# Linear attention two quarter blocks later, selection in three places, third blocks in banks of their own

## The diff under test

The third block (b = 2) of the recurrence goes into B[7], that of the last stage into B[5]; neither waits for a bank, and the readers of the block (ScalarE) follow. In the last stage everything of the linear attention behind the decayed keys (transposes, scores, states, outputs, sums, gates) stands two steps later on TensorE, ScalarE and VectorE; the decays and the decayed keys stay. The three calls of select, at step TOP_AT + 32 before, stand at TOP_AT + 32, + 33 and + 35, and the pool differences at + 36 instead of + 35. TOP_AT is 31, GLA_AT is (40, 56), DSA_AT is 68.

```diff
--- before.py
+++ after.py
@@ -1409,6 +1409,14 @@
 
 
 
+        def hgrn_bank(b):
+
+            return B[7] if b == 2 else B[b % 2]
+
+        def second_bank(b):
+
+            return B[5] if b == 2 else B[b % 2]
+
         def product_quarter(pe, n, bank, part, waits=None):
 
             for k in (2 * part, 2 * part + 1):
@@ -1510,12 +1518,12 @@
 
             for s in range(4 * len(HORDER)):
                 b, part = divmod(s, 4)
-                if part == 0 and b >= 2:
+                if part == 0 and b > 2:
                     bank_free(b)
                 if s == 0:
                     product_pair(pe, 4, B)
                 elif b >= 2:
-                    product_quarter(pe, n0 + b, B[b % 2], part)
+                    product_quarter(pe, n0 + b, hgrn_bank(b), part)
                 h, i = core_at(s)
                 if h is not None:
                     core(h, i)
@@ -1554,7 +1562,7 @@
                 act.wait_ge(used, n0 + b + 1)
                 if j:
                     act.wait_ge(vt_ps, j)
-                line(a.activation(hvT[:, :], B[b % 2][:, :], ACT.Copy), v_copied)
+                line(a.activation(hvT[:, :], hgrn_bank(b)[:, :], ACT.Copy), v_copied)
 
             def value_turned(h):
                 act.wait_ge(vt_ps, h + 1)
@@ -2015,9 +2023,9 @@
                 if s == 0:
                     product_pair(pe, 6, B)
                 elif 2 <= b < len(SECOND):
-                    if part == 0:
+                    if part == 0 and b > 2:
                         pe.wait_ge(epi_free, b - 1)
-                    product_quarter(pe, n0 + b, B[b % 2], part)
+                    product_quarter(pe, n0 + b, second_bank(b), part)
                 if s - LAST in OUT_AT:
                     out_part(pe, *OUT_AT[s - LAST])
                 if s == 10:
@@ -2032,16 +2040,16 @@
                     pool_mix(1)
                 for t in range(2):
                     at = s - GLA_AT[t]
-                    if at == 3:
+                    if at == 5:
                         keys_turn(t)
-                    elif at in (4, 7):
-                        gla_scores(2 * t + (at == 7))
-                    elif at == 5:
+                    elif at in (6, 9):
+                        gla_scores(2 * t + (at == 9))
+                    elif at == 7:
                         state_in(t)
-                    elif at in (9, 12):
-                        gla_out(2 * t + (at == 12))
                     elif at in (11, 14):
-                        gla_sum(2 * t + (at == 14))
+                        gla_out(2 * t + (at == 14))
+                    elif at in (13, 16):
+                        gla_sum(2 * t + (at == 16))
                 if s >= DSA_AT and (s - DSA_AT) % 2 == 0:
                     u = (s - DSA_AT) // 2
                     if u == 3:
@@ -2080,7 +2088,7 @@
                 if kind == "pgate" and t == 0:
                     act.wait_ge(ix_m, 1)
                 dst = z[kind][:, :] if kind == "qi" else z[kind][:, t, :]
-                line(s_.activation(dst, B[b % 2][:, :], ACT.Copy), epi_free)
+                line(s_.activation(dst, second_bank(b)[:, :], ACT.Copy), epi_free)
 
             def value_out(kind, t):
                 act.wait_ge(vt_ps, turned_at((kind, t)))
@@ -2192,14 +2200,14 @@
                     at = s - GLA_AT[t]
                     if at == 0:
                         decays(t)
-                    elif at == 4:
+                    elif at == 6:
                         keys_out(t)
-                    elif at in (5, 8):
-                        gla_scores(2 * t + (at == 8))
-                    elif at in (10, 13):
-                        gla_out(2 * t + (at == 13))
+                    elif at in (7, 10):
+                        gla_scores(2 * t + (at == 10))
                     elif at in (12, 15):
-                        gla_scale(2 * t + (at == 15))
+                        gla_out(2 * t + (at == 15))
+                    elif at in (14, 17):
+                        gla_scale(2 * t + (at == 17))
                 if s >= DSA_AT and (s - DSA_AT) % 2 == 0:
                     step((s - DSA_AT) // 2)
                 if s == LAST:
@@ -2387,10 +2395,10 @@
                     at = s - GLA_AT[t]
                     if at == 2:
                         decayed(t)
-                    elif at == 6:
+                    elif at == 8:
                         states(t)
-                    elif at in (13, 16):
-                        head_gated(2 * t + (at == 16))
+                    elif at in (15, 18):
+                        head_gated(2 * t + (at == 18))
                 r, odd = divmod(s - TOP_AT, 2)
                 if s == TOP_AT + 20:
                     dve.wait_ge(ix_k, line.value(ix_k))
@@ -2402,9 +2410,12 @@
                 if s == TOP_AT + 32:
                     dve.wait_ge(pl_o, 1)
                     line(v_.memset(chosen(0), 0.0))
-                    for i in range(1, TT):
-                        select(i)
+                    select(1)
+                if s == TOP_AT + 33:
+                    select(2)
                 if s == TOP_AT + 35:
+                    select(3)
+                if s == TOP_AT + 36:
                     pool_diff(1)
                 if s >= DSA_AT and (s - DSA_AT) % 2 == 0:
                     step((s - DSA_AT) // 2)
```

## What the kernel has to compute

```python
def hgrn2(h, w_in, w_o, out_gain, lb):          # gated recurrence, 8 heads of 128
    q, f, i, g = jnp.split(h @ w_in, [F, 2 * F, 2 * F + D_MODEL], axis=-1)
    log_forget = jnp.logaddexp(jnp.log(lb32), jnp.log1p(-lb32) + jax.nn.log_sigmoid(f32))
    k = (1.0 - lb32) * jax.nn.sigmoid(-f32)
    ...
    o = rms_norm(o, out_gain.reshape(H, dv)) * jax.nn.silu(g.astype(jnp.float32)).reshape(B, S, H, dv)
    return o.reshape(B, S, D_MODEL).astype(h.dtype) @ w_o

def gla_mixer(q, k, v, glog):                   # linear attention, 4 heads, chunks of 64
    b = jnp.cumsum(gf, axis=2)
    b_last = b[:, :, -1:]
    qe = qf * jnp.exp(b) * (dk ** -0.5)
    ke = kf * jnp.exp(-b)
    kd = kf * jnp.exp(b_last - b)               # the decayed keys
    A = jnp.einsum('bnihd,bnjhd->bnhij', qe, ke)
    A = jnp.where(tril, A, 0.0)
    o_intra = jnp.einsum('bnhij,bnjhv->bnihv', A, vf)
    U = jnp.einsum('bnjhd,bnjhv->bnhdv', kd, vf)
    decay = jnp.exp(b_last[:, :, 0])
    def step(S, inp):
        dec, u = inp
        return dec[..., None] * S + u, S
    _, S_prev = lax.scan(step, S0, (jnp.moveaxis(decay, 1, 0), jnp.moveaxis(U, 1, 0)))
    ...
    o_inter = jnp.einsum('bnihd,bnhdv->bnihv', qe, S_prev)
    return (o_intra + o_inter).reshape(B, T, H, dv)

def dsa_mixer(q, k, v, q_idx, k_idx, w_idx, rel_bias):   # attention over the best 128 keys of each row
    ...
        score = jnp.einsum('bqhs,bqh->bqs', s, wb.astype(jnp.float32) * (IDX_HEADS ** -0.5))
        score = jnp.where(visible[None], score, -jnp.inf)
        _, idx = lax.top_k(score, topk)
    ...

def second_block(x, norm_g, w_in, ...):
        h = rmsnorm(x, norm_g[l])
        p = jnp.einsum('btd,dc->btc', h, w_in[l])
        (gq, gk, gv, gz, ggate, dq, dk, dv, dgate, qi, ki, wi, pu, pgate) = split_cols(p)
        ...
        y_gla = o_gla * jax.nn.silu(ggate)
        y_dsa = o_dsa * jax.nn.silu(dgate)
        y_pool = pool_mixer(pu, pool_w[l], pool_scale[l]) * jax.nn.silu(pgate)
        y = jnp.concatenate([y_gla, y_dsa, y_pool], axis=-1)
        x = x + jnp.einsum('btc,cd->btd', y, w_out[l])
    return rmsnorm(x, final_norm_g)
```

## The kernel as it stood

| | us |
|---|---|
| median of 3 runs | 2460.03 (2458.93 to 2464.72) |
| profiled execution, own time | 2467.28 |
| its span | 2465.7 |
| TensorE (PE) busy in the span | 2406.0 (98%) |
| TensorE weight loads (PEld) | 1917.9 (78%) |
| VectorE (DVE) | 1280.3 (52%) |
| ScalarE (ACT) | 860.1 (35%) |
| GpSimd (POOL) | 182.2 (7%) |

### Its profile

The page is one execution under the profiler, slowest core; times in us unless marked ns, Lnnn a source line. Parts: engine busy times, 40 slices in busy tenths (PEclk is TensorE's granted clock), DMA queues, the critical chain, the costliest instruction groups (busy, mean ns, idle before and its releaser), DMA issues.

```text
span 2465.7 us, 30380 instructions
## 1 busy us (share of the span) xinstructions
PE 2406.0 (98%) x11030; PEld 1917.9 (78%) x11030; DVE 1280.3 (52%) x1975; ACT 860.1 (35%) x1320; POOL 182.2 (7%) x315
## 2 busy tenths in 40 slices
PE   7999999999899999999999999999999999999998
PEld 4888887776688888888888878888888888766666
DVE  5886334555578873343333355555533333578444
ACT  3222223566442232233222243334422222343343
POOL 1212000000001110000000023330000000100000
PEclk9999999999999999999999999999999999999999
DMA  7899333212148873223333222213233333321211
GB/s 269 268 288 285 108 94 96 75 55 60 52 152 288 285 234 106 84 85 94 94 107 99 86 68 59 60 52 86 86 94 102 94 112 93 73 73 43 65 51 52
DMA packets 420385, 285.27 MB, mean 116 GB/s; under 512 B 22690, under 2 KB 397788, under 8 KB 420304
## 3 DMA queue, kind: packets, MB, share of 16 engines
q1 hardware_dynamic: 397888, 207.64, 29.0%
q0 software_dynamic: 20896, 73.80, 8.9%
q10 hardware_dynamic: 1520, 2.77, 0.3%
HBM read 281.85 MB, written 6.72 MB: 117 GB/s over the span
## 4 chain that ended last, share of the span: by engine, by line
PE 91%; DVE 4%; DMA 1%; ACT 1%; SPq 1%; issue 1%; POOL 0%; ACTq 0%; DVEq 0%; POOLq 0%
PE bank L659 13%; PE bank L661 13%; PE bank L660 13%; PE bank L827 7%; PE bank L829 7%; PE bank L828 6%; PE bank L1420 4%; PE bank L1422 4%; PE bank L1421 4%; PE bank L1447 2%; PE bank L1074 2%; PE bank L694 1%; PE bank L696 1%; PE bank L695 1%; PE bank L1100 1%; PE bank L674 1%
## 5 line engine op out<-in xcount | busy, mean ns | idle before, releaser
L617 DVE TENSOR_TENSOR w_lo<-raw,w_hi 128x1024 fp32r<-128x1024 f32 (+1 forms) x333 | 435.7, 1308 | 433.6 <-ACT w_hi L599 428.9
L599 ACT ACTIVATE w_hi<-raw 128x1024 fp32r<-128x1024 f32 (+1 forms) x333 | 371.8, 1116 | 482.2 <-PE bank L661 242.9
L659 PE MATMUL bank<-h_hi,w_hi 128*128 128x512 f32 x1344 | 523.1, 389 | 2.6 <-DVE w_lo L617 2.6
L660 PE MATMUL bank<-h_lo,w_hi 128*128 128x512 f32 x1344 | 522.8, 389 | 0.0
L661 PE MATMUL bank<-h_hi,w_lo 128*128 128x512 f32 x1344 | 522.8, 389 | 0.0
L659 PEld LDWEIGHTS bank<-h_hi,w_hi 128*128 128x128 f32 x1344 | 252.2, 188 | 55.6 <-DVE w_lo L617 3.5
L661 PEld LDWEIGHTS bank<-h_hi,w_lo 128*128 128x128 f32 x1344 | 252.3, 188 | 52.7
L660 PEld LDWEIGHTS bank<-h_lo,w_hi 128*128 128x128 f32 x1344 | 252.3, 188 | 52.3
L827 PE MATMUL bank<-g_hi,w_hi 128*128 128x512 f32 x704 | 277.8, 395 | 0.0
L829 PE MATMUL bank<-g_hi,w_lo 128*128 128x512 f32 x704 | 276.0, 392 | 0.0
L828 PE MATMUL bank<-g_lo,w_hi 128*128 128x512 f32 x704 | 273.2, 388 | 0.0
(11 more groups left out here) (394 smaller groups left out, 3070.8 us busy)
## 6 DMA issues: line engine op xcount, KB each, us to landing
raw<-in_ffn_w_in SPq DMA_DIRECT2D x176, 512.0 KB, 3.8
ada<-in_ada_w POOLq DMA_DIRECT2D x128, 512.0 KB, 5.2
raw<-in_ffn_w_down SPq DMA_DIRECT2D x64, 704.0 KB, 4.5
raw<-in_hgrn_w_in SPq DMA_DIRECT2D x32, 512.0 KB, 4.0
raw<-in_attn_w_qkv SPq DMA_DIRECT2D x24, 512.0 KB, 3.7
raw<-in_w_in SPq DMA_DIRECT2D x22, 512.0 KB, 3.7
ada_first<-in_ada_w SPq DMA_DIRECT2D x16, 512.0 KB, 10.9
bias_scratch<-bias_lines POOLq DMA_DIRECT2D x14, 320.0 KB, 9.2
```

Of the source, the lines that this page charges most:

```text
L599: line(nc.scalar.activation(w_hi[:, n % 2, 0:k * P], raw[:, n % 4, 0:k * P], ACT.Copy), hi_ready)
L617: line(nc.vector.tensor_tensor(w_lo[:, n % 2, 0:k * P], raw[:, n % 4, 0:k * P], w_hi[:, n % 2, 0:k * P].bitcast(F32), ALU.subtract), lo_ready)
L659: nc.tensor.matmul(out_ap, wh, xh, start=(k == 0), stop=False)
L660: nc.tensor.matmul(out_ap, wh, xl, start=False, stop=False)
```

## Expected

The prediction took TensorE to bound the kernel, with VectorE as full where selection runs. Openings of 3 and 1 us plus 9 us in linear attention and selection summed to 13 us, so 2447 us, range 2440 to 2457.

## Timing with the edit

New time over old: 0.9977, so close to no change.

| | before | after |
|---|---|---|
| median, us | 2462.93 (20 runs) | 2457.48 (20 runs) |
| lowest to highest | 2458.93 to 2467.58 | 2452.68 to 2464.51 |
| profiled span, us | 2465.7 | 2456.0 |
| TensorE busy | 2406.0 | 2400.0 |
| mean granted clock | 0.987 | 0.989 |

The ratio is 0.9977, with a 95% interval of 0.9970 to 0.9984: 5.5 us faster by the medians, where 13 were forecast. The kernel before was measured again beside it and came to 2462.93 us in place of the 2460.03 of its first three runs.

A forecast was written before the change was run, and what follows sets the result against it.

The forecast's parts named there:

- First opening: Recurrence: an own bank removes the third block's 4.33 us wait, 2 us of waiting come back; gain about 3 us.
- Second opening: Opening of the last stage: 1.0 us of waiting for the first eviction goes.
- The key wait and the wait for split weights: Linear attention and selection: quarter blocks cover most of 6.3 us key-transpose waits; split, waiting 3.4 us, moves ahead of third selection.
- With residual waits of 1 to 2 us ... I count 9 us of the 21: Linear attention and selection: 9 us won of some 21, as VectorE has only some 5 us of idle time.
- the 21 us: Linear attention and selection: TensorE's waits for keys and split weights plus the low clock behind both long waits, some 21 us.
- The way to slower: VectorE's backlog returns as three long waits with clock drops, 30 us replacing 21, giving 2468 us; chance of slower 0.05.
- VectorE's limit: Last stage: VectorE's selection work sets the pace; freeing ScalarE's eviction leaves time within 2 us, ratio 0.997 to 0.9985.

## Afterwards

### Why the forecast of 13 us met 5.5 us

The main cause: moving the linear attention two steps later put ScalarE's copy and square of its third output behind, in ScalarE's list, the eviction of the first value block of the selected attention. That eviction waits for the pool differences, which VectorE does after the whole selection. In the changed kernel's trace TensorE waited 6.6 us for the square, and its clock was at the lower level behind the wait. With that one eviction freed of its wait the changed kernel takes 2447.39 us, ratio 0.9933 (0.9918 to 0.9948) to the kernel before, where the change as made has 0.9977. (This run and those below were timed beside the kernel before at 2463.86 us.)

*First opening, in the recurrence, forecast 3 us: right.* It was said that the third block loses its wait of 4.33 us for a bank and that some 2 us come back before the fourth, whose weights come from a chain the change leaves alone. The fourth block waits 2.38 us, and the recurrence as a whole comes out 3.5 us shorter in the two profiled executions.

*Second opening, in the last stage, forecast 1 us: right.* The wait of 1.0 us is gone, and the two executions show 1.4 us. With the two new banks alone, and nothing moved, the kernel took 2460.44 us, ratio 0.9981 (0.9972 to 0.9990) to the kernel before, or 4.7 us; 4 were forecast for both openings.

*The key wait and the wait for split weights: right.* Two quarter blocks were to cover most of TensorE's wait for the transposes of the decayed keys, and it fell from 6.3 us to 0.2. The longest wait for split weights fell from 3.4 to 1.9 us. VectorE's work did stay full and left residual waits of up to 1.9 us, as forecast.

*"With residual waits of 1 to 2 us ... I count 9 us of the 21": this step failed.* The moves in the last stage were to give 9 us; made alone, with the banks of before, they took 2462.76 us, ratio 0.9993 (0.9985 to 1.0002), which is 1.7 us and not clear of none. The count took VectorE to be the only engine that could hold TensorE up after the move, and put ScalarE's part at nothing without a reason. TensorE did gain on the old order: in the two profiled executions 13 us at the first softmax step, with the fourth head's outputs (3.6 us in the timeline, 2273.2 to 2276.8) and the third head's sum of squares (about 1 us) still to come, so some 8 us net. Then the 6.6 us wait for ScalarE and some 5 us of matmuls at 0.43 us in place of 0.23, worth over 2 us, took it back: from the first index score to the third softmax step the changed kernel took 138.2 us and the kernel before 138.8. What was not read was the third engine's list. Moving the linear outputs two steps later on ScalarE put them past the eviction of the first value block, which stands at the start of a block's steps. Before, that eviction made ScalarE wait 8.4 us and cost the kernel nothing that shows: freed of its wait in the old order, the kernel took 2462.95 us, ratio 0.9995 (0.9986 to 1.0005). The row was there to be seen: in ScalarE's timeline of before the eviction waits 8.36 us, two instructions behind the square of the third output. With the change, the linear output's two ScalarE instructions started 0.49 and 0.97 us behind the eviction that had waited 14.18 us, though TensorE had ended the output long before, at about 2254.

The Trainium skill says the same of such lists: "ScalarE/VectorE/GpSimdE queues are strict FIFO" (PSUM — Partial Sum Buffer, section Engine vs sequencer instructions). The trace agrees, by the 0.49 and 0.97 us just given.

Two smaller terms of that count were off as well. It took the clock to stay full behind the residual waits, as it had behind a wait of 2.2 us; behind the wait of 1.9 us it fell, to a mean of 0.75 over the 6.8 us from 2254.2, which is worth 1.7 us. And the 21 us counted some 1.3 us twice, as the clock was already low in the last part of the two long waits (0.64 from 2205.0 to 2207.4, 0.69 from 2270.0 to 2271.4).

*The way to slower*, three long waits of TensorE for a VectorE that has fallen behind, did not come. In the changed kernel VectorE had 8.91 us with nothing to do some 2 us after the pool differences, and once ScalarE was freed no wait for VectorE in the linear attention and selection exceeded 1.9 us. VectorE's limit, the rival that would have kept the gain small in any order, is excluded by that and by the 2447.39 us.

With ScalarE freed, the moves give 0.0048 of the time (0.9981 for the banks alone less 0.9933), about 12 us, or 7 to 16 with the two intervals. In the traces the stretch from the first index score to the third softmax step takes 129.4 us so, and 133.0 to 138.9 in the three executions with the old order, which is 4 to 9 us more. The 9 us forecast for the stage lie in both ranges; the missing term was ScalarE's.

### What to carry to other kernels

When a piece of work is moved later on several engines at once, read for each of these engines what it now stands behind, and what that waits for; an engine that is a third busy can still hold up the fullest one, since an idle wait in its list delays everything that follows. A long wait of an engine that is off the critical path is harmless only in the order in which it was seen. And ask of each wait whether it guards the part of a buffer that the instruction writes: here it did not, and in the new order taking it away was worth some 10.8 us, twice the change itself.

### What the runs showed of the hardware

TensorE's clock shows two speeds: matmuls of 512 columns start 0.23 us apart at the granted 2.4 GHz (1.00 of full speed from 2285 to 2290 us in the kernel before) and 0.43 us apart at 1.2 GHz (0.50 from 2280 to 2284), in these traces behind the waits of 3.4, 4.1, 4.3 and 6.6 us. How long it stays low behind the same 3.4 us wait for split weights differed between executions: some 13 us in the kernel before and with the new banks alone, some 4 us in the kernel before with the one ScalarE eviction freed of its wait. Windows of the first (first fence) and the last of these (second fence); the columns are the window, its length, the busy time (instructions) of TensorE, its weight loads, VectorE, ScalarE and GpSimd, the granted clock, the DMA share and GB/s:

```profile
2267.00:2290.00 23.00, 19.57 (x66) 13.49 (x65) 13.62 (x33) 6.40 (x13) 0.00 (x0) 0.70 0.16 46
```

```profile
2264.00:2280.00 16.00, 12.60 (x56) 8.46 (x55) 12.60 (x29) 4.13 (x8) 0.00 (x0) 0.89 0.24 66
```

The first is worth 6.9 us (0.30 of 23), the second 1.8 (0.11 of 16), so these two single traces differ by 5 us in one stretch, while the medians of their kernels differ by 0.9. A few us in one trace are no evidence without timed rounds.

The clock also fell in the changed kernel with no wait ahead, right behind the groups of small matmuls (of 64 and 128 columns) of a linear output. TensorE's timeline after:

```profile
2215.22 0.55 PE L1997 MATMUL bank<-z_gq,gst 48*96 48x64 f32 x4
2215.70 0.56 PE L1428 MATMUL bank<-h_hi,w_hi 128*128 128x512 f32 x1
...
2216.90 0.63 PE L1428 MATMUL bank<-h_hi,w_hi 128*128 128x512 f32 x1
...
2218.18 0.63 PE L1428 MATMUL bank<-h_hi,w_hi 128*128 128x512 f32 x1
...
2219.45 0.40 PE L1428 MATMUL bank<-h_hi,w_hi 128*128 128x512 f32 x1
```

Matmuls are back at the full pace at 2219.45. The same happened behind the second head's output (2226.05 to 2229.80), and behind the third's, where a wait of 1.9 us lies between:

```profile
2256.11 0.47 PE L1428 MATMUL bank<-h_hi,w_hi 128*128 128x512 f32 x1 [1.90 <-DVE w_lo L617]
...
2257.25 0.63 PE L1429 MATMUL bank<-h_lo,w_hi 128*128 128x512 f32 x1
2257.68 0.63 PE L1430 MATMUL bank<-h_hi,w_lo 128*128 128x512 f32 x1
```

In the kernel before the first head's output was followed by full pace. So it was with the moves alone, though TensorE's instructions there stand in the changed kernel's order (granted 1.00 from 2224 to 2228), so that order is not the whole reason. Why the clock fell stays open.
